# The prompt's expert sum: half on TensorE with two tokens a tile, half as rows on VectorE

## What was changed

64 of a token's 128 experts stay with TensorE: a gather now brings the 64 rows of two tokens (partitions 0 to 63 one token, 64 to 127 the next), so that there are 64 tiles in place of 128, in four buffers. The other 64 experts are gathered in the plain order, a row for each token on its own partition, and VectorE adds each with one multiply-add to `acc_0`. Of these 64 gathers 36 lie in the sample's attention (three buffers), 28 in block 0's branch stage (four buffers), behind its merges. The final norm adds the two parts. The layout of the values and queries in attention moves to make room. Core of the diff:

```diff
-EARLY = 13
-VR_0 = 6
+TILES = P // 2
+QT_N = TILES // NQ
+EARLY = 8
+VR_T, VR_R = 4, 3
+ROWS_C, ROWS_EARLY = 36, 3
...
-        def v_slot_0(n):
-
-            return (slot(0), slot(1), slot(2), slot(3), hcur, bg(WS * HALF - D, D))[n % VR_0]
+        def tile_slot(n):
+
+            return (slot(0), slot(1), slot(2), bg(2 * HALF, D))[n % VR_T]
+
+        def row_slot_0(n):
+
+            return (bg(2 * HALF + D, D), slot(3), hcur)[n % VR_R] if n < ROWS_C else slot(1 + n - ROWS_C)
...
+        TILE_STEPS = (*range(8), 9, 10, 11, 11, 12, 13, 14, 15)
...
+        ROW_ITEMS = (1, 3, 5, 6, 8, 10, 12, 14, 15)
+
+        def rows_behind(b, i):
+
+            items, first = (range(2, 8) if b == SB - 1 else ROW_ITEMS), ROWS_EARLY + len(ROW_ITEMS) * b
+            return [n for n, at in enumerate(items, first) if at == i]
...
+        ROWS_AFTER_MERGE = (8, 8, 7, 5)
...
@@ sync, attention(1), behind the last block of queries
                     sums_out(SB - 1)
+                    sp.wait_ge(row_summed, ROWS_C)
...
@@ gpsimd
-                    pool.wait_ge(idx_t_ok, 1)
-                    for n in range(P):
-                        pool.wait_ge(ring_free, RING + P + n - VR_0 + 1 if n >= VR_0 else min(P + n + 1, RING + P))
-                        if n == VR_0 - 1:
-                            pool.wait_ge(w_free, H_QKV[1] + QKV_HALVES + WS)
-                        pool.indirect_dma_start(v_slot_0(n), None, ev, bass.IndirectOffsetOnAxis(ap=idx_t0[:, n:n + 1], axis=0)).then_inc(v_in[n % VR_0], 16)
+                    pool.wait_ge(turned_ok, 1)
+                    for kind, n in order_c():
+                        if kind == "tile":
+                            if n < 3:
+                                pool.wait_ge(ring_free, P + n + 1)
+                            elif n == 3:
+                                pool.wait_ge(att[1]["kt"], 3 * SB)
+                            else:
+                                pool.wait_ge(tile_done, n - VR_T + 1)
+                            pool.indirect_dma_start(tile_slot(n), None, ev, bass.IndirectOffsetOnAxis(ap=idx_t0[:, n:n + 1], axis=0)).then_inc(v_in[n % VR_T], 16)
+                        else:
+                            if n == 0:
+                                pool.wait_ge(w_free, H_QKV[1] + QKV_HALVES + WS)
+                            elif n < VR_R:
+                                pool.wait_ge(ring_free, RING + P)
+                            else:
+                                pool.wait_ge(row_summed, n - VR_R + 1)
+                            pool.indirect_dma_start(row_slot_0(n), None, ev, bass.IndirectOffsetOnAxis(ap=idx_n[:, n:n + 1], axis=0)).then_inc(v_in[VR_T + n % VR_R], 16)
+                    pool.wait_ge(mm_done, U_BR[1] + 2)
+                    for n in range(ROWS_C, P - TILES):
+                        if n == ROWS_C + RING - 1:
+                            pool.wait_ge(bank_free, U_BR[1] + 3 + NB)
+                        elif n >= ROWS_C + RING:
+                            pool.wait_ge(row_summed, n - RING + 1)
+                        pool.indirect_dma_start(row_slot_0(n), None, ev, bass.IndirectOffsetOnAxis(ap=idx_n[:, n:n + 1], axis=0)).then_inc(ring_in[(n + 1) % RING], 16)
...
@@ tensor, attention(1)
-                    pe.wait_ge(v_in[n % VR_0], 16 * (n // VR_0 + 1))
+                    pe.wait_ge(v_in[n % VR_T], 16 * (n // VR_T + 1))
                     for j in range(NQ):
-                        ins = nc.tensor.matmul(ps[32 * j:32 * j + 32, 7 * 512:8 * 512], spread_0[q % 2][:, i * 32:(i + 1) * 32],
-                                               v_slot_0(n)[:, j * CH:(j + 1) * CH], start=(i == 0), stop=(i == 31))
-                    ins.then_inc(ring_free, 1)
+                        ins = nc.tensor.matmul(ps[32 * j:32 * j + 32, 7 * 512:8 * 512], spread_0[:, n * 32:(n + 1) * 32],
+                                               tile_slot(n)[:, j * CH:(j + 1) * CH], start=(i == 0), stop=(i == QT_N - 1))
+                    ins.then_inc(tile_done, 1)
...
@@ vector
+            def value_row(n):
+
+                if n < ROWS_C:
+                    dve.wait_ge(v_in[VR_T + n % VR_R], 16 * (n // VR_R + 1))
+                else:
+                    dve.wait_ge(ring_in[(n + 1) % RING], 16 * (P // RING + (n - ROWS_C) // RING + 1))
+                x, at = row_slot_0(n), coef_n[:, n:n + 1]
+                signal(V.scalar_tensor_tensor(acc_0, x, at, acc_0, ALU.mult, ALU.add) if n else V.tensor_scalar(acc_0, x, at, None, ALU.mult),
+                       row_summed, n + 1)
...
                         item(i)
                         if p and i == 9:
                             sums(b)
+                        for n in rows_behind(b, i) if p else ():
+                            value_row(n)
...
                         merge(c)
+                        if g:
+                            first = ROWS_C + sum(ROWS_AFTER_MERGE[:c])
+                            for r in range(first, first + ROWS_AFTER_MERGE[c]):
+                                value_row(r)
                     if g:
+                        dve.sem_inc(ring_free, P)
                         dve.wait_ge(fa_in, 64)
+                        link(V.tensor_tensor(acc, acc, acc_0, ALU.add))
                         final(ac(A1 + 2 * D, D), ac(A1 + 3 * D, D), ac(A1, D), 1)
```

More of the change, by code:

```diff
@@ L198, in build @@
         sel = sb("sel", [P, 2, TOPK], u32)
-        work = sb("work", [P, 1872])
+        work = sb("work", [P, 2432])
         ps = ctx.enter_context(nc.psum_tensor("ps", [P, 8 * 512], f32))
@@ L244, in build, with value_heads @@
         merged = [zn(CH * i, CH) for i in (1, 2, 3, 5)]
-        KBS, QBS = (G0 + 4 * D + 256, W0 + HALF), (G0 + 4 * D + 256, W0 + HALF + 2 * VW)
+        KBS, QBS = (G0 + 4 * D + 256, W0 + HALF), (G0 + 4 * D + 256, W0 + 2 * HALF - D)
         def values_at(p, t):
-            return (W0 + t * VW if t < 3 else W0 + HALF + (t - 3) * VW) if p else G0 + D
+            return W0 + t * VW if p else G0 + D
+        def value_heads(p, t, v0, vn):
+            return qts[:, v0:v0 + vn] if p and t == SB and v0 < KVH * HD else bg(values_at(p, t) - (KVH * HD if p and t == SB else 0) + v0, vn)
         skn = ac(A1 + 3 * D, D)
@@ L272, in slot @@
             return bg(G0 + (j % RING) * D, D)
+        FILLS_T, FILLS_R, FILLS_D = TILES // VR_T, ROWS_C // VR_R, (P - TILES - ROWS_C) // RING
         LATE_AT = (2 * PH - 2) * 2 * TOPK
@@ L280, in late_fills @@
         def late_fills(i):
-            return i // LR + 1 + ((LATE_AT - P) // RING if i % LR < RING else len(range(i % LR - RING, P, VR_0)))
+            return i // LR + 1 + ((LATE_AT - P) // RING + FILLS_D if i % LR < RING else FILLS_T)
         early_w = [bg(G0 + HALF * j, HALF).rearrange("p (k n) -> p k n", k=KT // 2) for j in range(3)]
@@ L367, in r3_fills @@
             j, late = r3_turns[i], 4 * TOPK
-            before = (LATE_AT - P) // RING + len(range(j, late, LR)) if j < RING else len(range(j - RING + LR - RING, P, VR_0))
+            before = (LATE_AT - P) // RING + FILLS_D + len(range(j, late, LR)) if j < RING else FILLS_T if j == RING else FILLS_R
             return before + r3_turns[:i + 1].count(j)
@@ L374, in r3_before @@
             return earlier[-1] if earlier else None
-        def v_slot_0(n):
-            return (slot(0), slot(1), slot(2), slot(3), hcur, bg(WS * HALF - D, D))[n % VR_0]
-        idx_0, wts_0, dots_0, coef_0, coef_t0, idx_f0 = [zn(3328 + P * i, P) for i in range(6)]
-        idx_t0 = idx_f0.bitcast(u32)
-        spread_0 = [bg(G0 + 4 * D + 1024 * i, 1024) for i in range(2)]
+        def tile_slot(n):
+            return (slot(0), slot(1), slot(2), bg(2 * HALF, D))[n % VR_T]
+        def row_slot_0(n):
+            return (bg(2 * HALF + D, D), slot(3), hcur)[n % VR_R] if n < ROWS_C else slot(1 + n - ROWS_C)
+        idx_0, wts_0, dots_0, gel_0, idx_f0 = [zn(3328 + P * i, P) for i in range(5)]
+        idx_t0 = idx_f0[:, 0:TILES].bitcast(u32)
+        acc_0 = wk(0, D)
+        idx_d, coef_d = wk(D, P), wk(D + P, P)
+        idx_n, coef_n = wk(D + 2 * P, P - TILES).bitcast(u32), wk(D + 2 * P + TILES, P - TILES)
+        spread_0 = bg(G0 + 4 * D, TILES * 32)
         sum_0 = ac(A1 + 7680, CH)
@@ L417, in build @@
         ring_free = sem("ring_free")
-        u_in, v_in = [sem(f"u_in{i}") for i in range(UR)], [sem(f"v_in{i}") for i in range(VR_0)]
+        u_in, v_in = [sem(f"u_in{i}") for i in range(UR)], [sem(f"v_in{i}") for i in range(VR_T + VR_R)]
         ring_in = [sem(f"ring_in{i}") for i in range(RING)]
@@ L426, in build @@
         late_in = ring_in + v_in[:LR - RING]
-        r3_in = ring_in + v_in[LR - RING:]
-        idx_ok, idx_tr, idx_t_ok = sem("idx_ok"), sem("idx_tr"), sem("idx_t_ok")
+        r3_in = ring_in + v_in[LR - RING:2 * (LR - RING)]
+        tile_done, row_summed = sem("tile_done"), sem("row_summed")
         coef_ok, coef_tr, spread_ok = sem("coef_ok"), sem("coef_tr"), sem("spread_ok")
-        coef_t_ok = sem("coef_t_ok")
+        turned_ok = sem("turned_ok")
```

(106 more changed lines are left out.)

## What the kernel has to compute

```python
def peer_layer(h, w_query, sub_keys, expert_u, expert_v):
    ...
    def block(args):
        xb, ib, wb = args
        u = jnp.take(expert_u, ib, axis=0)
        a = jax.nn.gelu(jnp.einsum('nd,nhkd->nhk', xb, u, preferred_element_type=jnp.float32), approximate=False)
        coef = (a * wb).astype(xb.dtype)
        return jnp.einsum('nhk,nhkd->nd', coef, jnp.take(expert_v, ib, axis=0))
```

## Where the time went without the edit

| | before |
|---|---|
| median of 3 runs | 4641.16 us (4629.31 to 4645.19) |
| span of the profiled execution (the same execution's time, from first to last instruction) | 4649.2 us |
| TensorE busy | 3819.8 us (82%) |
| VectorE busy | 2873.2 us (62%) |
| ScalarE busy | 716.5 us (15%) |
| GpSimd busy | 1524.6 us (33%) |
| DMA, mean over the span | 374 GB/s |

### One profiled run, no edit

How to read it: one execution, slowest core, us unless ns; L and a number is a source line. 1 busy time by engine, 2 the same in 40 slices (tenths; PEclk the granted TensorE clock), 3 DMA queues, 4 the chain that set the end, 5 groups by cost and what they waited for, 6 DMA issues and landing times.

```text
span 4649.2 us, 34164 instructions
## 1 busy us (share of the span) xinstructions
PE 3819.8 (82%) x11856; PEld 1830.3 (39%) x11856; DVE 2873.2 (62%) x3871; ACT 716.5 (15%) x1674; POOL 1524.6 (33%) x1102
## 2 busy tenths in 40 slices
PE   4879989999889899899999896233355799999896
PEld 0333334444344444444444343122344544444342
DVE  2322117988433311277767887999999865666567
ACT  0111001100122210110111011111376400000000
POOL 0000003443433200035442466666665322222223
PEclk8989999999899999999999998566677899999998
DMA  9989998998999978899999999999999799999998
GB/s 373 362 325 337 377 338 334 349 357 355 374 407 409 367 261 318 324 375 384 363 362 394 391 389 385 405 397 407 402 401 382 292 412 386 421 421 421 421 421 340
DMA packets 385255, 1736.82 MB, mean 374 GB/s; under 512 B 26432, under 2 KB 30048, under 8 KB 231248
## 3 DMA queue, kind: packets, MB, share of 16 engines
q0 software_dynamic: 150336, 1079.53, 57.4%
q1 hardware_dynamic: 234768, 655.39, 37.1%
HBM read 1703.00 MB, written 33.13 MB: 373 GB/s over the span
## 4 chain that ended last, share of the span: by engine, by line
PE 35%; DMA 29%; DVE 23%; issue 9%; ACT 1%; POOL 1%; SPq 0%; another core or an unknown queue 0%; DVEq 0%; POOLq 0%; PEldq 0%; ACTq 0%
PE ps L990 27%; DVE big L2384 8%; DMA big<-in_peer_u,sel 6%; DMA big<-in_peer_v,sel 6%; DMA big<-in_w_in 3%; DMA activations<-in_peer_v,sel 3%; DMA activations<-in_peer_u,sel 3%; DMA big<-in_w_ada 2%; PE ps L1091 2%; DVE activations L2425 2%; PE ps L1150 2%; DMA big<-in_peer_v,zone 2%; DMA zone<-in_peer_u,sel 2%; DVE work L1944 1%; PE ps L1128 1%
## 5 line engine op out<-in xcount | busy, mean ns | idle before, releaser
L990 PE MATMUL ps<-big,activations 128*128 128x512 f32 x4032 | 1772.4, 599 | 63.1 <-DMA big<-in_w_in 14.5
L990 PEld LDWEIGHTS ps<-big,activations 128*128 128x128 f32 x4032 | 766.3, 192 | 1051.5 <-issue 979.3
L957 POOL DMA_INDIRECT big<-in_peer_u,sel x224 | 373.5, 1668 | 246.2 <-DVE zt L2384 99.5
L1386 PE MATMUL ps<-ident,big 128*128 128x128 f32 x512 | 99.8, 347 | 357.2 <-DMA big<-in_peer_u,sel 295.3
L2090 DVE CUSTOM_DVE_ANT_0 big<-big 128x2048 f32<-128x2048 f32 x128 | 289.0, 2290 | 41.7 <-DMA big<-in_peer_u,sel 40.2
L2029 DVE SCALAR_TENSOR_TENSOR big<-big,work 128x2048 f32<-128x2048 f32 x115 | 270.5, 2352 | 66.8 <-DMA big<-in_peer_v,sel 64.0
L925 POOL DMA_INDIRECT big<-in_peer_u,sel x128 | 215.2, 1681 | 288.8 <-DVE zone L2090 251.9
L2019 DVE CUSTOM_DVE_ANT_0 big<-big 128x2048 f32<-128x2048 f32 x114 | 260.0, 2290 | 75.7 <-DMA big<-in_peer_u,sel 74.0
L2384 DVE CUSTOM_DVE_ANT_0 big<-big,zone 128x2048 f32<-128x2048 f32 x112 | 251.6, 2282 | 0.5 <-DVE activations L2051 0.2
L2384 DVE CUSTOM_DVE_ANT_0 big<-big,activations 128x2048 f32<-128x2048 f32 x112 | 251.5, 2283 | 0.3
L2425 DVE SCALAR_TENSOR_TENSOR activations<-big,work,activations 128x2048 f32<-128x2048 f32 x75 | 176.3, 2351 | 112.6 <-DMA big<-in_peer_v,sel 111.7
(11 more groups left out here) (289 smaller groups left out, 4891.8 us busy)
## 6 DMA issues: line engine op xcount, KB each, us to landing
big<-in_w_in SPq DMA_DIRECT2D x84, 2048.0 KB, 10.3
big<-in_w_ada SPq DMA_DIRECT2D x48, 2048.0 KB, 12.4
big<-in_w_out SPq DMA_DIRECT2D x24, 2048.0 KB, 11.5
big<-in_peer_w_query SPq DMA_DIRECT2D x24, 2048.0 KB, 9.8
misc<-in_peer_v SPq DMA_DIRECT2D x43, 1024.0 KB, 9.1
zt<-in_peer_v SPq DMA_DIRECT2D x43, 1024.0 KB
zone<-in_peer_v SPq DMA_DIRECT2D x42, 1024.0 KB
big<-in_w_branch_a SPq DMA_DIRECT2D x12, 2048.0 KB, 19.7
```

Of the source, the lines that this page charges most:

```text
L957: pool.indirect_dma_start(u_slot(m), None, eu, bass.IndirectOffsetOnAxis(ap=sel[:, t % 2, k:k + 1], axis=0)).then_inc(u_in[m % UR], 16)
L990: ins = nc.tensor.matmul(bank(bk), acts[:, k, b * P:(b + 1) * P], w[:, n % WS, k], start=(start and k == 0), stop=(stop and k == KT // 2 - 1))
L1386: ins = nc.tensor.transpose(bank(4 + x % 4)[:, (TURNED * i + k) * P:(TURNED * i + k + 1) * P], turned_rows_at[k][:, (2 * j + i) * P:(2 * j ...
```

## Timing with the edit

The edit cost 1.0% of the run time.

The changed kernel takes 4687.58 us (median of 4, 4682.07 to 4690.4) against 4638.35 us before: the ratio is 1.010, with a 95% interval of 1.0082 to 1.0118. It is slower by 49 us. The profiled execution after spans 4687.3 us; that of before spans 4649.2 us, 11 us above its median, and from the group of blocks 1 to 3 on it is some 9 us longer than the one after. That difference lies behind the change and none of the runs explains it.

What follows compares the result with a forecast made beforehand. In attention, TensorE (80.5 us of an 89 us block) and the DMA engines (0.98 busy) were taken to bound the kernel almost equally. 4641 - 53 (attention) + 24 (branch stage) gave about 4612 us, range 4580 to 4648.

Steps and rivals of the forecast that it cites:

- 53 us gained in the sample's attention: Sample's attention: 48 us from three blocks, some 11 from the last, some 4 from the opening, less 10 for VectorE and shallower queues.
- 24 lost in block 0's branch stage: Block 0's branch stage: 28 gathers, 29.4 MB, delay it by 8 us a step, about 24 us in all.
- the room in a 44 us step: Branch stage step at 286 GB/s: up to 404 there is room for 5.2 MB; eight rows want 8.4, 8 us of delay.
- nearly idle there: Block 0's branch stage: VectorE's added work, 66 us, fits because that engine is nearly idle.
- 16 us a block: Sample's attention: halved tiles save about 16.9 us of TensorE time, thinner gathers leave 71 us; blocks go from 89 to about 73.
- 10 us for this in the whole kernel: Sample's attention: taken off the gain for softmax maxima waiting behind VectorE's rows and for shallower queues, 10 us.
- 11 less were forecast: Last block of queries in the sample's attention: it loses 11 products, some 11 us.
- VectorE's multiply-adds: Blocks of queries: VectorE receives nine rows a block at 2352 ns, 21 us on top of 33.3.
- The opening stretch: Start of the sample's attention, at 414 GB/s: it waits for 11 gathers where it waited for 13, some 4 us gained.
- The way to the other side: Branch stage's weights pay for 29.4 MB (73 us), VectorE's rows hold attention's gain to 45: about 4669 us; chance of slower 0.13.

## Looking back

### Why the prediction was wrong

The forecast was 4612 us and faster: 53 us gained in the sample's attention, 24 lost in block 0's branch stage. Measured were 4687.58 us, and by the traces 8 us gained in attention and 58.8 lost behind it.

**The main cause.** A row gather brings one expert row for each of the 128 tokens, and VectorE adds it with one multiply-add. The 28 row gathers and multiply-adds in block 0's stretch (from the end of attention to the next group) make it 58.8 us longer, 361.1 us against 302.3. With these rows left out and all else as changed, the stretch took 302.6 us and the kernel 4627.72 us, 0.9972 of the time before (0.9953 to 0.9991). The gain in attention that was to pay for it did not come: a block of queries took 88.2 us, against 88.7 before.

**The branch stage: right mechanism, undersized.** The forecast let the gathers compete with the weights for DMA time, and took the room in a 44 us step as 404 GB/s, seen in attention, less the 286 GB/s of that step: 8 us of delay for eight rows, three such steps, 24 us, with nothing of its own for the ends of the stage, where it saw less room. The failing step is this reckoning of the room.

Read from the busy share of the DMA engines it comes out. In the third of the four steps before, they were busy for 0.79 of the time, so moving 286 GB/s already took them 34.8 of the 44 us, a rate of 362 GB/s when busy. The room was 9.2 us, and eight gathers (8.4 MB, at the 404 GB/s and share of 0.98 of attention, 412 when busy) take 20: 55 us in all, and the step took 55.3 us in place of 43.9, at a share of 0.99. The larger miss lies at the start. Up to the second merge the shares before were 1.04 for 21 us and 0.88 for 45, which left 4.6 us of room. Twelve gathers (30.5 us by the same rate) went out there, so that an estimate by these shares is 25.9 us of delay; measured were 25.7 (93.3 us against 67.7). The last step has seven gathers, 17.8 us, in a room of 8.4 us (0.81 of 44 us busy): 9.4 us by estimate, 9.7 measured. The three make 46.8 us, where the forecast had 24. The 2 MB loads of `w_in` in this stage took 15.9 us to land in the median, before 7.8, and with the 28 rows left out 7.8 again. The Trainium skill says in "DMA: Bandwidth & Descriptors", section "Queues, rings and completion order", that an SDMA engine takes the queues that have work in turn, packet by packet. This case agrees in kind, by the 15.9 us against 7.8; the turns themselves no run shows.

The other 12.1 us lie behind the stage, and the sum had nothing for them. The last five multiply-adds, 11.9 us, and a wait of 4.8 us for the last row gather stand on VectorE in front of the prompt's final norm and with it of the residual; TensorE then waits 2.6 and 7.2 us for output weights, where it waited for at most 0.4 before. With 24 of the 28 gathers left out and every multiply-add kept, the stretch still took 319.1 us, 16.8 more than before. Some 10 of these are the DMA time of the four gathers that were left, at the start of the stage (30.4 us of waiting for the first weights against 20.2 with no rows); the others, by the chain of waits, are the last five multiply-adds. From the second merge to the end of the stage the multiply-adds cost nothing: 89.4 us with and without them. That VectorE is "nearly idle there" was true of its busy time, and of its order only as far as the last merge.

**The attention: the gain was smaller, and its replacement took it back.** The forecast saw 16 us a block: 16.9 us of products saved on TensorE, and the DMA time of seven gathers fewer, since both filled the block. With VectorE's rows left out a block took 77.9 us, so 10.8 us were there. The failing step is that what filled the block before would also set its new length. The products fell by 14.6 us, and without the rows TensorE was still busy for 67.3 of 78.5 us, where the forecast's saving would leave 63.6 (80.5 - 16.9); its granted clock was 0.93 there and 0.98 before. The chain of waits through that block holds no DMA any more, where it held 14.6 us before; but it holds 12.5 us on VectorE, before 5.8, with TensorE's share unchanged (58.1 us, before 57.4). So TensorE and, between its pieces, mostly the softmax end last there. What a shorter softmax would give was not tried.

Of those 10.8 us, VectorE's rows took back 10.3. The forecast allowed 10 us for this in the whole kernel; it was 10 a block. The multiply-adds alone are 3.0 us (80.9 us a block on rows that lay ready). The other 7.3 appear only where VectorE waits for freshly gathered rows: with all gathers made and no multiply-adds a block took 77.8 us, with both 88.2, and VectorE then waited 20.2 us for rows in three blocks, 6.7 a block. The trace shows the way to TensorE in one block: a row gather stands in one queue with the tile gathers (64 rows each of two tokens), which wait for TensorE; VectorE waits for the row; the softmax waits behind VectorE; TensorE waits for the softmax. Moving the row gathers two rows ahead took VectorE's waits away and turned the rest around: GpSimd waited 186.4 us in three blocks for VectorE to free row buffers, TensorE for its tiles, and a block took 97.6 us. The last block and the closing of attention took 103.7 us against 103.5, where 11 less were forecast; what held them was not looked into.

**What held.** VectorE's multiply-adds took 2347 ns each in a block, as forecast. The opening stretch, from the first wait for its loads to the first block's queries, fell from 55.1 us (1231.55 to 1286.65) to 48.5 (1228.10 to 1276.58), 6.6 where 4 were forecast. The way to the other side that the forecast named, that the weights pay for all 29.4 MB while VectorE's rows hold attention, is the way it went, but not in its sizes: it had 73 us of cost and 45 of gain, 4669 us, and 58.8 and 8 were measured.

### What to carry to other kernels

Room on the DMA engines is read from their busy share, not from GB/s against a peak seen in another stage: traffic that runs at 362 GB/s when busy leaves less room than 404 less its mean rate suggests. It is read for each stretch in which the new transfers land: here the start of the stage had 4.6 us of room for twelve gathers, a later step 9.2 us for eight. Work that is moved to an idle engine still takes a place in that engine's order; ask which softmax, merge or norm stands behind it, and on what it will wait. Behind the early merges the added work was free, in front of the final norm it was not. Two consumers fed from one in-order queue are coupled, and with a few buffers each neither of the two orders tried freed the one from the other.

### What the runs showed of the hardware that had not been expected

A gather takes GpSimd up to three times as long to issue while VectorE runs a multiply-add with two operands in SBUF, 2.92 us against 0.94. GpSimd's row gathers of the kernel after, while VectorE ran four such multiply-adds from 1670.32 to 1679.83 us:

```profile
1672.94 2.92 POOL L983 DMA_INDIRECT big<-in_peer_v,work  x1 [15.80 <-DVE work L2167]
1676.17 2.09 POOL L983 DMA_INDIRECT big<-in_peer_v,work  x1 [0.30 <-issue]
1678.56 2.08 POOL L983 DMA_INDIRECT big<-in_peer_v,work  x1 [0.30 <-issue]
1680.94 0.94 POOL L983 DMA_INDIRECT big<-in_peer_v,work  x1 [0.30 <-issue]
```

Behind the multiply-adds the issue is back at 0.94 us. In one stretch of attention (1356 to 1434 us) a tile gather took 1563 ns on average in the kernel after, 1615 with the multiply-adds on rows that lay ready, and 936 with every gather but 33 of the 36 multiply-adds left out. The Trainium skill has a rule for it in "SBUF — State Buffer", section "Who interferes with whom": a VectorE instruction with two SBUF inputs contends with a GpSimd instruction that reads SBUF. The trace agrees as to the times; what the two contend for no run shows. In the changed kernel's attention one such issue, of 2.50 us, stands in the queue ahead of a row gather that VectorE waits for.
